# The input norm's weight moves from GpSimd onto ScalarE's and VectorE's splitting of the projection weights

## The chip, the core and the metric

The kernel runs on one core of one Trainium2 chip. Its time is the device time of one execution in microseconds (us); the kernel before took 2455.5 us in the median of three runs (2455.24 to 2462.67). The engines are TensorE (PE; its weight loads are PEld), VectorE (DVE), ScalarE (ACT), GpSimd (POOL) and the DMA queues, of which SP issues most.

## What is computed

One layer of a hybrid encoder step over 1024 prompt frames and 32 sample frames. The part that the change touches is its first: RMSNorm of the input rows, with the weight `ln_in_w`, and one projection.

```
def rmsnorm(x, w):
    y = x * lax.rsqrt(jnp.mean(x * x, axis=-1, keepdims=True) + EPS)
    return y * w

hproj = rmsnorm(x, ln_in_w) @ w_in          # (1056, 2048) @ (2048, 6224)
qkv, z_g, b_g, a_g, cq, ckv, kr, z_m = jnp.split(hproj, points, axis=-1)
qkv, new_conv = causal_short_conv(qkv, conv_buf, w_conv)     # then silu
# ... gated delta rule on q, k, v; latent attention on cq, ckv, kr; gates silu(z_g), silu(z_m)
y = x + jnp.concatenate([o_g, o_m], axis=-1) @ w_out         # and a final rmsnorm
```

## The kernel before

The program runs in stages, one after the other: `project` (the projection, the first 1187 us), `delta_rule`, `attend` and `project_out`. Only `project` is touched.

`project` keeps all 1056 tokens, transposed, in SBUF, as a rounded high part `hn_hi` and the rest `hn_lo`. It goes over 49 tiles of output columns. Tile 0 ("bakr") has 80 columns, all others 128; tiles 1 to 8 are "latent", 9 to 32 "qkv", 33 to 48 "gate". For each tile the weights, 16 blocks of 128 input rows, come by DMA into the one buffer `w_raw` (`load_w`). Then GpSimd multiplies them in place by the norm's weight (`weigh`, L221), ScalarE rounds them into `w_hi` (`high`, L267), VectorE subtracts to get `w_lo` (`low`, L346), and TensorE forms the product (`product`, L460) as three products of parts, hi·hi, hi·lo and lo·hi, over three chunks of 352 tokens: 144 matmuls a tile. `w_hi`, `w_lo` and the accumulators are doubled, `w_raw` is not: `load_w(t)` waits for `low(t-1)`.

Behind a product, VectorE's `move` takes the accumulators out and multiplies by the token's 1/rms (`rstd_b`; L368 for qkv, L372 for the others). For qkv it then runs the four-tap convolution (one L380 and three L383). ScalarE applies SiLU (L290, L294) and issues the store (L299, L301).

Each engine's order is written out in the code. On ScalarE and VectorE, `high(t+1)` and `low(t+1)` stand at the head of step t, so behind the previous tile's `move`, convolution, SiLU and store. Only three tiles differ. `high(0)` stands behind `token_tile(1)`, `high(1)` behind `token_tile(3)`, and `low(0)` and `low(1)` likewise on VectorE. A `token_tile` is the rounding and subtracting of one 128-token tile of x, which TensorE has turned (`turn`, L447); the turns of the later token tiles lie between the matmuls of the first products. Tile 2's `high` and `low` stand behind the `move` of tile 0, while TensorE runs the last third of tile 1 alone.

SP's queue issues `load_x(2)`, `load_w(1)`, `load_x(3)` in this order, so x tile 3 is queued behind a load that waits for `low(0)`.

The 1/rms itself comes late in this start: VectorE's `var` (L397), GpSimd's power of -1/2 (L227, `rstd`), nine VectorE products that put it on a diagonal (`diag`, L401), and TensorE's `spread` (L475), which stands ahead of the third chunk of tiles 0 and 1.

Of the kernel before, what the change touches and what calls it, by code (L numbers as in the profile page):

```python
# [5 lines left out]
F32 = mybir.dt.float32  # L6
F32R = mybir.dt.float32r
ACT = mybir.ActivationFunctionType
AX = mybir.AxisListType

P = 128
# [11 lines left out]
KT = D_MODEL // P  # L23
# [19 lines left out]
R_CONV, R_LN, R_QN, R_KVN, R_GN = 0, 96, 112, 116, 120  # L43
# [56 lines left out]
W_TILES = GATE_FIRST + 2 * HEADS  # L100


def project(nc, a, d, cols, ident, out, g_all, g_hi, g_lo, beta, eg, egl, edl):
# [13 lines left out]
    with ExitStack() as ctx:  # L117
        s = Space(nc, ctx, "proj")
        W = TOKEN_TILES * HEADS
        hn_hi, hn_lo = (s.sb(n, [P, KT, T], F32R) for n in ("hn_hi", "hn_lo"))  # L120
        w_raw = s.sb("w_raw", [P, KT, P])
# [25 lines left out]
                      decays=["alog", "beta", "e", "ln", "g_hi", "eg"], tail=["tails"])  # L147
        DVE = Ledger(s, "dve", start=["ssq", "var", "diag", "zero"], low=["h3", "l0", "l1", "l2", "l3"], lo=["lo"], moved=["e0", "e1", "e2"],
                     conv=["c0", "c1", "c2", "c3"], decays=["v", "neg", "min", "max", "beta1", "beta", "sum", "times", "g", "g_lo"])
        POOL = Ledger(s, "pool", start=["mhalf", "ones", "rstd"], weighed=["w"], state=["state", "tails"], decays=["pad"])  # L150
        rows_in, ident_in, state_in, bakr_in = (s.sem(n) for n in ("rows_in", "ident_in", "state_in", "bakr_in"))
        x_in, stored = ([s.sem(f"{n}{u}") for u in range(2)] for n in ("x_in", "stored"))
        w_in, tails_out = s.sem("w_in"), s.sem("tails_out")
# [3 lines left out]
        size = lambda t: BAKR if t == 0 else P  # L157
        tokens = lambda t: DEC if t == PROMPT_TILES else P
        first_use = lambda t: 16 * (t + 2)

        def stores(t):

# [49 lines left out]
        @block.gpsimd  # L212
        def _(pool):
            POOL.done(pool.memset(mhalf[:], -0.5), 0, "mhalf")
            ACTS.wait(pool, 0, "params")
            POOL.done(pool.memset(ones, 1.0), 0, "ones")

            def weigh(t):
                n = size(t)
                pool.wait_ge(w_in, first_use(t))  # L220
                POOL.done(pool.tensor_tensor(w_raw[:, :, 0:n], w_raw[:, :, 0:n], cols[:, 0, R_LN:R_LN + KT][:, :, None].to_broadcast([P, KT, n]), ALU.mult), t, "w")  # L221

            weigh(0)
            weigh(1)
            DVE.wait(pool, 0, "var")
            POOL.wait(pool, 0, "mhalf")
            POOL.done(pool.tensor_tensor(rstd[:], var[:], mhalf[:], ALU.pow), 0, "rstd")  # L227
            PE.wait(pool, PROMPT_TILES - 1, "xT3")
            ACTS.wait(pool, PROMPT_TILES - 1, "sq")
            POOL.done(pool.memset(ba[:, T:], 0.0), 0, "pad")  # L230
            for t in range(W_TILES):
                if t >= 1 and t + 1 < W_TILES:
                    weigh(t + 1)
                name, j = kind(t)
                if name == "qkv":
                    b = t % 2
                    DVE.wait(pool, j - 2, "c3")
                    DVE.wait(pool, 0, "zero")
                    POOL.done(pool.tensor_copy(pre[:, b, PRE + SEQ:PRE + SAMPLE_AT], cols[:, 1, bass.ds(j, PRE, step=QKV_TILES)]), j, "state")
                    DVE.wait(pool, t, "e2")  # L240
                    for g, first in enumerate((SEQ, ROW - PRE)):
                        last = pool.tensor_copy(tails[:, g, :, j:j + 1].rearrange("p i j -> p (i j)"), pre[:, b, first:first + PRE])  # L242
                    POOL.done(last, j, "tails")

        @block.scalar
        def _(act):
# [15 lines left out]

            def high(t):
                n = size(t)
                POOL.wait(act, t, "w")
                PE.wait(act, t - 2, "p2")
                ACTS.done(act.copy(w_hi[:, t % 2, :, 0:n], w_raw[:, :, 0:n]), t, "hi")  # L267

            def spread(r):
                PE.wait(act, 0, f"rb{r}")  # L270
# [55 lines left out]
        def _(dve):  # L326
# [16 lines left out]
            def low(t):  # L343
                n = size(t)
                ACTS.wait(dve, t, "hi")
                DVE.done(dve.tensor_tensor(w_lo[:, t % 2, :, 0:n], w_raw[:, :, 0:n], w_hi[:, t % 2, :, 0:n].bitcast(F32), ALU.subtract), t, "lo")  # L346

            def move(t):
                name, j = kind(t)
# [1847 lines left out]
```

## Time and profile before

| what | value |
|---|---|
| median of three runs | 2455.5 us |
| the profiled execution | 2460.21 us, its span 2458.4 us |
| TensorE, VectorE, ScalarE, GpSimd busy | 93%, 43%, 30%, 19% of the span |
| mean granted TensorE clock | 0.971 |
| GpSimd's `weigh`, L221 | 49 instructions, 175.6 us |
| ScalarE's `high`, L267 | 49 instructions, 92.9 us |
| VectorE's `low`, L346 | 49 instructions, 111.5 us |
| VectorE's convolution, L383 | 72 instructions, 172.7 us |

The profiled execution lies 4.7 us above the median. A group's mean mixes short and long instances where these differ, so single instances are read from the timeline. Instructions of the same kind overlap: one starts before the record of the last ends, and the spacing of their starts, not the duration of one, is what a row of them costs. The granted clock is 1.0 at 2.4 GHz and 0.5 at 1.2 GHz.

### The profile page before, as it was taken

How to read it: one execution, taken by the hardware profiler on the slowest of the kernel's cores; microseconds unless marked ns; L12 is line 12 of the kernel's file. 1: busy time of each engine (PE TensorE's matmuls, PEld its weight loads, DVE VectorE, ACT ScalarE, POOL GpSimd, SP SyncE). 2: the span in 40 equal slices, each digit the busy share in tenths (PEclk: the TensorE clock that was granted, in tenths of full speed). 3: DMA queues.
4: the chain of work that ended last, by engine and by line, in shares of the span. 5: the costliest groups of instructions: out<-in, count | busy, mean ns of one | idle time of the engine just before them, and what ended most of it. 6: DMA issues, size and time to landing. Idle time of an engine off the chain costs nothing. (4 is left out here: it accounts for less than half of the span.)

```text
span 2458.4 us, 37000 instructions
## 1 busy us (share of the span) xinstructions
PE 2292.6 (93%) x15280; PEld 2230.8 (91%) x15280; DVE 1060.5 (43%) x1738; ACT 745.7 (30%) x1863; POOL 463.1 (19%) x287
## 2 busy tenths in 40 slices
PE   6899999999999999999569999598999998999997
PEld 5899999999999999999469999487989987999997
DVE  3311254554554411111167767464555553333343
ACT  4210101101101111111347775313444443333344
POOL 1111121221221211111234554110000000111111
PEclk8999999999999999999879999799999999999999
DMA  5222122122122221221345542536222209749464
GB/s 167 58 77 70 61 70 79 62 70 78 62 69 79 78 74 61 74 79 44 86 96 123 140 88 70 174 114 188 67 58 85 75 28 304 235 122 286 127 192 122
DMA packets 329748, 257.72 MB, mean 105 GB/s; under 512 B 32573, under 2 KB 308366, under 8 KB 326286
## 3 DMA queue, kind: packets, MB, share of 16 engines
q1 hardware_dynamic: 301774, 219.33, 31.8%
q10 hardware_dynamic: 27808, 36.03, 4.1%
q8 instruction: 122, 2.00, 0.4%
q14 instruction: 44, 0.36, 0.0%
HBM read 192.42 MB, written 62.91 MB: 104 GB/s over the span
## 5 line engine op out<-in xcount | busy, mean ns | idle before, releaser
L460 PE MATMUL proj_acc<-proj_hn_hi,proj_w_hi 128*128 128x352 f32 (+1 forms) x2352 | 762.8, 324 | 7.5 <-DVE proj_hn_lo L341 6.6
L460 PE MATMUL proj_acc<-proj_hn_lo,proj_w_hi 128*128 128x352 f32 (+1 forms) x2352 | 755.1, 321 | 0.0
L460 PE MATMUL proj_acc<-proj_hn_hi,proj_w_lo 128*128 128x352 f32 (+1 forms) x2352 | 754.7, 321 | 0.0
L460 PEld LDWEIGHTS proj_acc<-proj_hn_hi,proj_w_hi 128*128 128x128 f32 (+1 forms) x2352 | 440.2, 187 | 9.1 <-issue 7.1
L460 PEld LDWEIGHTS proj_acc<-proj_hn_lo,proj_w_hi 128*128 128x128 f32 (+1 forms) x2352 | 440.9, 187 | 0.6
L460 PEld LDWEIGHTS proj_acc<-proj_hn_hi,proj_w_lo 128*128 128x128 f32 (+1 forms) x2352 | 439.7, 187 | 0.8
L221 POOL TENSOR_TENSOR proj_w_raw<-proj_w_raw,all_cols 128x2048 f32<-128x2048 f32 (+1 forms) x49 | 175.6, 3584 | 420.2 <-DMA proj_w_raw<-in_w_in 420.2
L372 DVE TENSOR_TENSOR proj_act_out<-proj_acc,proj_rstd_b 128x352 f32<-128x352 f32 (+1 forms) x75 | 39.1, 524 | 364.6 <-PE proj_acc L460 353.4
L346 DVE TENSOR_TENSOR proj_w_lo<-proj_w_raw,proj_w_hi 128x2048 fp32r<-128x2048 f32 (+1 forms) x49 | 111.5, 2276 | 161.6 <-ACT proj_w_hi L267 161.6
L383 DVE SCALAR_TENSOR_TENSOR proj_act_out<-proj_pre,all_cols,proj_act_out 128x1059 f32<-128x1059 f32 x72 | 172.7, 2399 | 2.5
L2063 DVE TENSOR_TENSOR mixo_w_lo<-early_weights,mixo_w_hi 128x2048 fp32r<-128x2048 f32 x47 | 107.7, 2293 | 149.7 <-ACT mixo_w_hi L2023 149.7
L2131 PE MATMUL mixo_acc<-mixo_m_hi,mixo_w_hi 128*128 128x384 f32 (+1 forms) x512 | 167.6, 327 | 3.1 <-DMA mixo_m_lo<-scratch_mix 3.1
L290 ACT ACTIVATE proj_act_out<-proj_act_out 128x1059 f32<-128x1059 f32 x24 | 26.1, 1089 | 474.6 <-DVE proj_act_out L383 474.6
L2131 PE MATMUL mixo_acc<-mixo_m_hi,mixo_w_lo 128*128 128x384 f32 (+1 forms) x512 | 166.2, 325 | 0.0
L2131 PE MATMUL mixo_acc<-mixo_m_lo,mixo_w_hi 128*128 128x384 f32 (+1 forms) x512 | 166.2, 325 | 0.0
L267 ACT CAST proj_w_hi<-proj_w_raw 128x2048 fp32r<-128x2048 f32 (+1 forms) x49 | 92.9, 1895 | 124.2 <-DVE proj_act_out L372 94.2
L368 DVE TENSOR_TENSOR proj_pre<-proj_acc,proj_rstd_b 128x352 f32<-128x352 f32 (+1 forms) x96 | 39.1, 429 | 182.4 <-PE proj_acc L460 179.9
L294 ACT ACTIVATE proj_act_out<-proj_act_out 128x1056 f32<-128x1056 f32 x16 | 17.4, 1087 | 305.0 <-DVE proj_act_out L372 305.0
L242 POOL COPY proj_tails<-proj_pre 128x3 f32<-128x3 f32 x48 | 19.9, 446 | 430.9 <-DVE proj_pre L368 430.9
L2131 PEld LDWEIGHTS mixo_acc<-mixo_m_hi,mixo_w_hi 128*128 128x128 f32 x512 | 96.1, 188 | 3.7 <-issue 3.7
L2131 PEld LDWEIGHTS mixo_acc<-mixo_m_lo,mixo_w_hi 128*128 128x128 f32 x512 | 96.2, 188 | 0.0
L2131 PEld LDWEIGHTS mixo_acc<-mixo_m_hi,mixo_w_lo 128*128 128x128 f32 x512 | 96.1, 188 | 0.0
(297 smaller groups left out, 3993.9 us busy)
## 6 DMA issues: line engine op xcount, KB each, us to landing
proj_w_raw<-in_w_in SPq DMA_DIRECT2D x48, 1024.0 KB, 5.7
early_weights<-in_w_out SPq DMA_DIRECT2D x48, 1024.0 KB, 6.3
scratch_qkv<-proj_act_out ACTq DMA_DIRECT2D x24, 529.5 KB, 2.9
gdn_qkv<-scratch_qkv SPq DMA_DIRECT2D x8, 1536.0 KB, 8.4
gdn_Lrep<-scratch_blocks SPq DMA_DIRECT2D x18, 512.0 KB
scratch_gate<-proj_act_out ACTq DMA_DIRECT2D x16, 528.0 KB, 2.7
mixo_y<-in_x_prompt SPq DMA_DIRECT2D x8, 1024.0 KB, 8.8
out_y_prompt<-mixo_y SPq DMA_DIRECT2D x8, 1024.0 KB, 5.2
```

The costliest lines, as they stand in the source:

```text
L221: POOL.done(pool.tensor_tensor(w_raw[:, :, 0:n], w_raw[:, :, 0:n], cols[:, 0, R_LN:R_LN + KT][:, :, None].to_broadcast([P, KT, n]), ALU.mu ...
L242: last = pool.tensor_copy(tails[:, g, :, j:j + 1].rearrange("p i j -> p (i j)"), pre[:, b, first:first + PRE])
L267: ACTS.done(act.copy(w_hi[:, t % 2, :, 0:n], w_raw[:, :, 0:n]), t, "hi")
L290: ACTS.done(act.activation(act_out[:, b], act_out[:, b], ACT.Silu), j, "silu")
L294: ACTS.done(act.activation(act_out[:, b, 0:T], act_out[:, b, 0:T], ACT.Silu), QKV_TILES + j, "silu")
L346: DVE.done(dve.tensor_tensor(w_lo[:, t % 2, :, 0:n], w_raw[:, :, 0:n], w_hi[:, t % 2, :, 0:n].bitcast(F32), ALU.subtract), t, "lo")
L368: last = dve.tensor_tensor(pre[:, b, first + shift:end + shift], acc[b][c][:, first - NW * c:end - NW * c], rstd_b[:, first:end], ALU.mult)
L372: last = dve.tensor_tensor(act_out[0:n, b, cut(c)], acc[b][c][0:n, 0:NW], rstd_b[0:n, cut(c)], ALU.mult)
L383: DVE.done(dve.scalar_tensor_tensor(y, pre[:, b, n:n + CONV], w[n], y, ALU.mult, ALU.add), j, f"c{n}")
L460: last = pe.matmul(acc[b][c][0:n, 0:NW], w[:, b, k, 0:n], h[:, k, cut(c)], start=(k == 0 and i == 0), stop=(k == KT - 1 and i == 2))
L2063: DVE.done(dve.tensor_tensor(w_lo[:, i % 2], early.tile(i % 2), w_hi[:, i % 2].bitcast(F32), ALU.subtract), i - 1, "lo")
L2131: last = pe.matmul(acc[i % 4][:, 0:n], w[:, i % 2, k], mixed_tile(h, g, k)[:, 0:n], start=(k == 0 and x == 0), stop=(k == KT - 1 and x == 2))
```

## The change

`weigh` and its mark on GpSimd are gone; GpSimd keeps the power, two memsets and the small copies of the convolution's edge rows. `norm(k)` is the column of the norm's weight for block k, one value for each of the 128 partitions. `high` is now sixteen ScalarE copies, one a block, each with that column as its scale, and waits for the DMA itself. `low` is sixteen VectorE instructions, one a block, (raw times the column) minus `w_hi`. The marks `hi` and `lo` are set by the last of each sixteen. SP, TensorE and the rest of the program keep their order.

```
-            def weigh(t):
-                n = size(t)
-                pool.wait_ge(w_in, first_use(t))
-                POOL.done(pool.tensor_tensor(w_raw[:, :, 0:n], w_raw[:, :, 0:n], cols[:, 0, R_LN:R_LN + KT][:, :, None].to_broadcast([P, KT, n]), ALU.mult), t, "w")
-
-            weigh(0)
-            weigh(1)
...
             for t in range(W_TILES):
-                if t >= 1 and t + 1 < W_TILES:
-                    weigh(t + 1)
...
+        norm = lambda k: cols[:, 0, R_LN + k:R_LN + k + 1]
...
             def high(t):
                 n = size(t)
-                POOL.wait(act, t, "w")
+                act.wait_ge(w_in, first_use(t))
                 PE.wait(act, t - 2, "p2")
-                ACTS.done(act.copy(w_hi[:, t % 2, :, 0:n], w_raw[:, :, 0:n]), t, "hi")
+                for k in range(KT):
+                    last = act.activation(w_hi[:, t % 2, k, 0:n], w_raw[:, k, 0:n], ACT.Copy, scale=norm(k))
+                ACTS.done(last, t, "hi")
...
             def low(t):
                 n = size(t)
                 ACTS.wait(dve, t, "hi")
-                DVE.done(dve.tensor_tensor(w_lo[:, t % 2, :, 0:n], w_raw[:, :, 0:n], w_hi[:, t % 2, :, 0:n].bitcast(F32), ALU.subtract), t, "lo")
+                for k in range(KT):
+                    last = dve.scalar_tensor_tensor(w_lo[:, t % 2, k, 0:n], w_raw[:, k, 0:n], norm(k), w_hi[:, t % 2, k, 0:n].bitcast(F32), ALU.mult, ALU.subtract)
+                DVE.done(last, t, "lo")
```

ScalarE at the start, from the sum of squares of token tile 1 to that of token tile 2. Before:

```order
L261 ACTIVATE proj_act_out,proj_ssq<-proj_spare 128x2048
L267 CAST proj_w_hi<-proj_w_raw 128x16x80
L255 CAST proj_hn_hi<-proj_side 128x4x128 x2
L255 CAST proj_hn_hi<-proj_acc 128x4x128
L261 ACTIVATE proj_act_out,proj_ssq<-proj_pre 128x2048
```

After:

```order
L253 ACTIVATE proj_act_out,proj_ssq<-proj_spare 128x2048
L260 ACTIVATE proj_w_hi<-proj_w_raw,all_cols 128x80 x16
L247 CAST proj_hn_hi<-proj_side 128x4x128 x2
L247 CAST proj_hn_hi<-proj_acc 128x4x128
L253 ACTIVATE proj_act_out,proj_ssq<-proj_pre 128x2048
```

`high(0)` keeps its place, and sixteen instructions stand there for one. VectorE behind the diagonal, from the memsets of `pre` (`zero`) over the moves of tiles 0 and 1 with `low(2)` between them. Before:

```order
L401 TENSOR_SCALAR proj_act_out<-all_ident,proj_rstd 32x32
L405 MEMSET proj_pre 128x3 x2
L372 TENSOR_TENSOR proj_act_out<-proj_acc,proj_rstd_b 80x352 x3
L346 TENSOR_TENSOR proj_w_lo<-proj_w_raw,proj_w_hi 128x2048
L372 TENSOR_TENSOR proj_act_out<-proj_acc,proj_rstd_b 128x352 x3
```

After:

```order
L397 TENSOR_SCALAR proj_act_out<-all_ident,proj_rstd 32x32
L401 MEMSET proj_pre 128x3 x2
L368 TENSOR_TENSOR proj_act_out<-proj_acc,proj_rstd_b 80x352 x3
L341 SCALAR_TENSOR_TENSOR proj_w_lo<-proj_w_raw,all_cols,proj_w_hi 128x128 x16
L368 TENSOR_TENSOR proj_act_out<-proj_acc,proj_rstd_b 128x352 x3
```

`low(2)` stays between the two moves, as sixteen instructions that also read the norm's column from `all_cols`. GpSimd from the memset of `ones` on. Before:

```order
L216 MEMSET proj_rows 128x128
L221 ISA
L221 TENSOR_TENSOR proj_w_raw<-proj_w_raw,all_cols 128x16x80
L221 TENSOR_TENSOR proj_w_raw<-proj_w_raw,all_cols 128x2048
L227 TENSOR_TENSOR proj_rstd<-proj_var,proj_mhalf 128x9
L230 MEMSET proj_spare 16x96
L221 TENSOR_TENSOR proj_w_raw<-proj_w_raw,all_cols 128x2048 x9
```

After:

```order
L217 MEMSET proj_rows 128x128
L221 ISA
L221 TENSOR_TENSOR proj_rstd<-proj_var,proj_mhalf 128x9
L224 MEMSET proj_spare 16x96
L231 COPY proj_pre<-all_cols 128x3
```

The two weighings ahead of the power and all behind it are gone; nothing else on GpSimd changes its order.

## Rows read from the trace of the kernel before

**Rows 1.** Busy us by stretch: PE, PEld, DVE, ACT, POOL, granted clock, DMA share, GB/s

```profile
125.00:1187.00 1062.00, 1061.46 (x6683) 1060.90 (x6681) 372.73 (x317) 133.75 (x96) 207.59 (x117) 1.00 0.22 68
705.60:728.50 22.90, 22.90 (x146) 22.90 (x145) 11.95 (x9) 3.00 (x2) 5.58 (x4) 1.00 0.23 70
```

**Rows 2.** Timeline of one qkv tile: start, us, engine and work, idle before

```profile
707.11 3.61 POOL L221 TENSOR_TENSOR proj_w_raw<-proj_w_raw,all_cols 128x2048 f32<-128x2048 f32 x1
...
707.14 7.41 DVE L383 SCALAR_TENSOR_TENSOR proj_act_out<-proj_pre,all_cols,proj_act_out 128x1059 f32<-128x1059 f32 x3
...
718.07 2.29 DVE L346 TENSOR_TENSOR proj_w_lo<-proj_w_raw,proj_w_hi 128x2048 fp32r<-128x2048 f32 x1 [3.52 <-ACT proj_w_hi L267]
```

**Rows 3.** Lines L383 and L401: durations in ns, min/median/max, first and last start

```profile
L383 DVE SCALAR_TENSOR_TENSOR proj_act_out<-proj_pre,all_cols,proj_act_out x72: 1321/1323/4694, 295.2 to 827.7; 128x1059 f32<-128x1059 f32 x72
...
L401 DVE TENSOR_SCALAR proj_act_out<-all_ident,proj_rstd x9: 223/275/3729, 83.9 to 89.0; 128x128 f32<-128x128 f32 x8, 32x32 f32<-32x32 f32 x1
```

**Rows 4.** Timeline around tile 0's weights: ScalarE, VectorE, SP's queue, TensorE

```profile
18.67 1.25 ACT L267 CAST proj_w_hi<-proj_w_raw 128x1280 fp32r<-128x1280 f32 x1
...
20.14 1.48 DVE L346 TENSOR_TENSOR proj_w_lo<-proj_w_raw,proj_w_hi 128x1280 fp32r<-128x1280 f32 x1
...
21.65 0.38 SPq L181 DMA_DIRECT2D proj_w_raw<-in_w_in  x1
...
30.04 1.12 PE L447 MATMUL proj_side<-all_ident,proj_spare 128*128 128x128 f32 x4 [3.26 <-DMA proj_spare<-in_x_prompt]
```

**Rows 5.** Timeline around tile 1's weights: ScalarE, VectorE, TensorE

```profile
38.47 1.89 ACT L267 CAST proj_w_hi<-proj_w_raw 128x2048 fp32r<-128x2048 f32 x1
...
40.95 2.28 DVE L346 TENSOR_TENSOR proj_w_lo<-proj_w_raw,proj_w_hi 128x2048 fp32r<-128x2048 f32 x1
...
43.29 0.43 PE L460 MATMUL proj_acc<-proj_hn_hi,proj_w_hi 128*128 128x352 f32 x1 [0.92 <-DVE proj_w_lo L346]
```

**Rows 6.** Timeline around the diagonal: GpSimd, VectorE, TensorE

```profile
83.98 3.60 POOL L221 TENSOR_TENSOR proj_w_raw<-proj_w_raw,all_cols 128x2048 f32<-128x2048 f32 x1
...
83.94 5.25 DVE L401 TENSOR_SCALAR proj_act_out<-all_ident,proj_rstd 128x128 f32<-128x128 f32 x9 [1.92 <-POOL proj_rstd L227]
...
89.29 3.57 PE L475 MATMUL proj_side<-proj_act_out,proj_rows 128*128 128x128 f32 x16 [7.79 <-DVE proj_pre L405]
```

**Rows 7.** Timeline around tile 2's weights: ScalarE, VectorE, TensorE's first matmul of tile 2

```profile
102.21 1.91 ACT L267 CAST proj_w_hi<-proj_w_raw 128x2048 fp32r<-128x2048 f32 x1 [1.11 <-DVE proj_act_out L372]
...
104.15 2.29 DVE L346 TENSOR_TENSOR proj_w_lo<-proj_w_raw,proj_w_hi 128x2048 fp32r<-128x2048 f32 x1 [2.43 <-ACT proj_w_hi L267]
...
108.54 0.32 PE L460 MATMUL proj_acc<-proj_hn_hi,proj_w_hi 128*128 128x352 f32 x1
```

**Rows 8.** Timeline: instructions of the two new kinds, eight in a row, elsewhere

```profile
1218.21 2.45 ACT L801 ACTIVATE gdn_dLb<-gdn_dL,gdn_nlam 128x128 f32<-128x128 f32 x8 [2.57 <-DVE gdn_nlam L866]
...
1271.62 2.15 DVE L912 SCALAR_TENSOR_TENSOR gdn_R<-gdn_b,gdn_nle,gdn_R 128x128 f32<-128x128 f32 x8
```

**Rows 9.** Lines L801 and L912, durations in ns as in the third group

```profile
L801 ACT ACTIVATE gdn_dLb<-gdn_dL,gdn_nlam x72: 384/566/602, 1218.2 to 1484.9; 128x128 f32<-128x128 f32 x72
...
L912 DVE SCALAR_TENSOR_TENSOR gdn_R<-gdn_b,gdn_nle,gdn_R x72: 340/343/351, 1271.6 to 1535.2; 128x128 f32<-128x128 f32 x72
```

**Rows 10.** Timeline: small ScalarE copies and VectorE subtractions with no pointer operand

```profile
7.87 0.26 ACT L248 COPY all_cols<-proj_side 128x121 f32<-128x121 f32 x1 [5.86 <-PE proj_side L437]
8.03 0.23 ACT L249 COPY all_cols<-proj_side 128x72 f32<-128x72 f32 x1
...
81.06 0.48 DVE L341 TENSOR_TENSOR proj_hn_lo<-proj_side,proj_hn_hi 128x128 fp32r<-128x128 f32 x2
```

**Rows 11.** Busy us by stretch, as in the first group, after short and long TensorE waits

```profile
43.00:45.00 2.00, 1.71 (x12) 1.69 (x13) 0.24 (x1) 0.01 (x1) 0.00 (x0) 1.00 0.01 4
57.00:63.00 6.00, 5.61 (x28) 5.11 (x29) 0.24 (x1) 1.11 (x2) 0.00 (x0) 0.72 0.32 134
```

**Rows 12.** Timeline: the TensorE wait that the second of these stretches follows

```profile
57.39 0.36 PE L460 MATMUL proj_acc<-proj_hn_hi,proj_w_hi 128*80 128x352 f32 x1 [2.79 <-DVE proj_hn_lo L341]
```

More of the change, by code:

```diff
@@ L149, in project @@
                      conv=["c0", "c1", "c2", "c3"], decays=["v", "neg", "min", "max", "beta1", "beta", "sum", "times", "g", "g_lo"])
-        POOL = Ledger(s, "pool", start=["mhalf", "ones", "rstd"], weighed=["w"], state=["state", "tails"], decays=["pad"])
+        POOL = Ledger(s, "pool", start=["mhalf", "ones", "rstd"], state=["state", "tails"], decays=["pad"])
         rows_in, ident_in, state_in, bakr_in = (s.sem(n) for n in ("rows_in", "ident_in", "state_in", "bakr_in"))
```

## The prediction

> **What bounds the kernel now.** I read the busy time by stretch first, then TensorE's waits, then the start instant by instant. From 125 to 1187 us TensorE is busy in 1061.46 of 1062 us at clock 1.00, and a tile takes 22.9 us in which VectorE works 12 and ScalarE 3 [rows 1]. So over 46 of the 49 tiles the preparation of the weights is hidden, and whatever makes it cheaper gains nothing there; the first question is whether it stays hidden. The second is the start, where TensorE does wait: for the load behind tile 0's `low` [rows 4], for tile 1's `low` [rows 5] and, longest, for the diagonal [rows 6]. There every step of the weights stands on the path or within a few us of it.
>
> **What sixteen instructions cost.** Both new kinds run elsewhere in this program, eight in a row at 128x128 with a pointer operand: ScalarE's scaled copy takes 2.45 us for eight, VectorE's three-operand instruction 2.15 [rows 8]. Two such eights, less 0.1 for the overlap where they join, are 4.8 and 4.2 us. The steps they replace take 1.89 and 2.28 [rows 5]. So `high` grows by 2.9 us and `low` by 1.9, and as `low` waits for the last of `high`, the pair grows by 4.8. Tile 0's blocks have 80 columns, 48 fewer. From 1280 to 2048 elements a copy grows by 0.64 us and a subtraction by 0.80 [rows 4, 5], 0.83 and 1.04 ns an element, so sixteen small ones are cheaper by 0.6 and 0.8: 4.2 and 3.4 us.
>
> The rows differ from the new instructions in details: ScalarE's writes plain and not rounded floats, VectorE's reads one operand from PSUM. The cheap end is the spacing without a pointer operand, 0.16 us from one copy's start to the next, and 0.48 us for two subtractions [rows 10]: 2.7 and 3.8 us for sixteen. The dear end is no overlap at all, 0.384 and 0.343 us each [rows 9]: 6.1 and 5.5. I take the rows of eight, since they have kind, size and pointer right.
>
> A rule speaks here against many small instructions. The Trainium skill, "VectorE: DVE Perf Modes", section "The TRN2 errata — SBUF-src ops pay a fixed extra latency per instruction", says that a VectorE or ScalarE instruction on SBUF pays a fixed cost each time and advises tiles of 512 elements or more; its table gives VectorE 58 cycles plus one an element. By that figure a VectorE instruction of 128 would be 0.19 us, an estimate, the sixteen 3.1 and the whole sum below about 3.3 us smaller; the row of eight has 0.27 each, and the row decides. The rule's direction agrees with it, since one instruction of 2048 elements costs 2.28 us there and sixteen of 128 cost 4.2.
>
> **Steady tiles.** In a qkv tile GpSimd's weighing starts with the convolution, and the first of VectorE's three long instructions then lasts 4.69 us where an undisturbed one lasts 1.32 [rows 2, 3]: the three take 7.41 us and not 4. Without the weighing the convolution ends 3.4 us earlier, and SiLU, store and `high` behind it on ScalarE start 3.4 us earlier. Then the pair takes 4.8 us more. `low` ended at 720.36; it will end 1.4 us later, at 721.8, and the next product starts at 728.5 [rows 1, 2]. Nothing waits: 0 us. Latent and gate tiles have no convolution in front, so `low` starts over 7 us earlier in the tile, and 4.8 us more is hidden there too. The next load starts when `low` ends and loses a wait for GpSimd of 3.6 us [rows 2]; it has nearly a tile for that.
>
> **Tile 0.** `high(0)` starts at 18.67, when ScalarE is free, not when the weights are there, so dropping GpSimd's step ahead of it gains nothing (its row shows no idle time in front). It will end at 22.9 and `low(0)` at 26.3 instead of 21.62 [rows 4]: 4.7 us. Behind `low(0)` wait SP's load of tile 1's weights, issued at 21.65, and the x tile queued behind that load, for which TensorE waits until 30.04; on VectorE the whole of token tile 2 stands behind it as well. All of it moves by **+4.7**.
>
> **Tile 1.** `high(1)` then starts at 43.2, ends at 48.0, and `low(1)` ends at 52.2, where it ended at 43.23 [rows 5]: 9.0 us later, of which 4.7 is carried. TensorE waited only 0.92 us for it and will wait 5.1. **+4.3**.
>
> **The clock behind these waits.** After a TensorE wait of 2.79 us [rows 12] the granted clock was 0.72 over the next 6 us, part of it at 1.2 GHz; after the wait of 0.92 it stayed at 1.00 [rows 11]. 0.28 of 6 us is 1.7 us of work lost. A wait of 5.1 us at tile 1 should pay the same: **+1.7**.
>
> **The diagonal.** GpSimd's weighing of tile 2 starts at 83.98, in the middle of VectorE's nine products for the diagonal. One of them lasts 3.73 us where the median is 0.28 [rows 3, 6]. TensorE waits for them, 7.79 us in all [rows 6]. Without the weighing the nine take 1.8 and not 5.25 us: **-3.45**. The power on GpSimd ahead of it keeps its time. The wait stays above 4 us, so I leave the clock after it as it was.
>
> **Tile 2.** `high(2)` starts behind the move of tile 0 at 102.21; its pair ended at 106.44, 2.1 us ahead of TensorE's first matmul of tile 2 at 108.54 [rows 7]. That cover is gone: 102.21 + 4.8 + 4.2 is 111.2, and TensorE waits 2.7 us. **+2.7**, and as the wait is as long as the one of 2.79 us, **+1.7** for the clock. Tile 3 has a whole tile again.
>
> **Sum.** 4.7 + 4.3 + 1.7 - 3.45 + 2.7 + 1.7 = 11.7 us. On the profiled execution, 2460.2 us, that is 2472; the median before is 4.7 us lower, so the forecast is 2455.5 + 11.7, about **2467 us**. Nothing behind `project` changes. The measurement of this kernel can tell about 0.3% from no change, 7.4 us; the forecast is beyond that, though not by much.
>
> **Rivals.**
> - *The small instructions overlap better, and the kernel is not slower.* At the cheap end (2.7 and 3.8 us; for tile 0, 0.6 and 0.8 less, as above) `low(0)` ends at 23.8, +2.2; `low(1)` at 47.2, another +1.8, after a wait of 2.6 us; `low(2)` at 108.7, +0.2. With the diagonal's -3.45 the sum lies between +0.7 and +2.4, depending on the clock at tile 1: 2457 us. It decides once the spacings lie below some 0.25 us on ScalarE and 0.22 on VectorE, where my sum falls under 7.4. For it speaks the row without pointers, against it the rows of eight.
> - *They do not overlap at all.* With 6.1 and 5.5 us (5.5 and 4.7 for tile 0) the terms are 7.3, 6.9, 1.7, -3.45, 5.3 and 1.7, together 19.5: 2475 us. A steady tile still hides it, since `low` ends 4.0 us later with 8.1 to spare. Against it speaks that eight in a row take 2.45 and 2.15 us [rows 8], not the 3.07 and 2.74 of eight such durations.
> - *The steady qkv tiles become bound.* `high` and `low` together would have to pass 9.0 + 6.7 = 15.7 us, 0.49 an instruction. At 0.55 each the pair takes 17.6, and 24 tiles wait 1.9 us each: 46 us more and past 2510. No row supports such a spacing.
> - *Faster.* The only gain on the path is the diagonal's, 3.45 us, and with its clock loss gone another 1.7. Even if the pairs cost nothing, that does not reach 7.4 us. It would need a faster product, and the matmuls run at clock 1.00 without a gap as it is.
>
> **How the numbers follow.** I give the forecast 0.66, the cheap rival 0.19, the dear one 0.09, bound steady tiles 0.03, a gain 0.03. Of the forecast's own case a small part, with one clock loss missing and spacings a little lower, falls inside 7.4 us. So slower 0.70, same 0.27, faster 0.03. The range for 8 in 10 reaches from the cheap rival's lower end, 2456, to just past the dear one, 2476.
>
> **What will show it.** In the changed profile: sixteen scaled copies in about 4.8 us and sixteen VectorE instructions in about 4.2; TensorE's first turn behind tile 0 near 34.7; a wait of about 5 us for `low` at tile 1 and one near 2.7 at tile 2, with the lower clock behind them; a wait for the diagonal near 4.3 and no VectorE instruction of 3.7 us in it; three convolution instructions of 1.32 us each; and from tile 3 on a TensorE without gaps at 22.9 us a tile. A gap in the steady tiles, or a pair of steps under 7 us together, would make the prediction wrong.

## The result and the profile after

The changed kernel takes 2473.51 us (median of 4 runs, 2470.85 to 2475.5), the kernel before 2457.58 beside it (4 runs, 2455.24 to 2462.67). The ratio is 1.0055, with a 95% interval of 1.0042 to 1.0068: slower by 0.55%, about 13.5 us. The two medians lie further apart, 15.9 us; the ratio fits a time before of some 2460 us, which the kernel before has in the 25 runs beside the experiments (2473.51/2460.09). The profiled execution of the changed kernel took 2475.5 us, span 2473.7; that of before 2460.2, span 2458.4.

| | before | after |
|---|---|---|
| busy GpSimd, us | 463.1 | 265.1 |
| busy ScalarE, us | 745.7 | 887.0 |
| busy VectorE, us | 1060.5 | 1070.1 |
| last copy of `project` starts at, us | 1188.3 | 1200.8 |
| from there to the end of the span, us | 1270.1 | 1272.9 |

So 12.5 of the 15.3 us between the two spans are in `project`. Its last copy, in the timeline of before and of the changed kernel (columns as explained below):

```profile
1188.31 0.37 ACT L321 COPY proj_rows<-proj_side 72x256 f32<-72x256 f32 x1 [0.40 <-ACT proj_act_out L294]
...
1200.83 0.37 ACT L315 COPY proj_rows<-proj_side 72x256 f32<-72x256 f32 x1 [0.40 <-ACT proj_act_out L288]
```

Next the two lines on VectorE that GpSimd no longer holds up, as durations in ns (min/median/max), answering [rows 3]:

```profile
L379 DVE SCALAR_TENSOR_TENSOR proj_act_out<-proj_pre,all_cols,proj_act_out x72: 1321/1323/1325, 307.7 to 836.8; 128x1059 f32<-128x1059 f32 x72
...
L397 DVE TENSOR_SCALAR proj_act_out<-all_ident,proj_rstd x9: 223/281/286, 94.2 to 95.8; 128x128 f32<-128x128 f32 x8, 32x32 f32<-32x32 f32 x1
```

The long ones of 4694 and 3729 ns are gone. The convolution's 72 instructions take 95.2 us in place of 172.7, and none of it shows in the time.

The timeline of the changed kernel (start, us, engine, line, operation, tiles, how many, and in brackets the idle time before and what ended it), in the order of the prediction: tile 0, tile 1, the next two places where TensorE can be compared, the diagonal, tile 2. These rows answer [rows 4 to 7] and [rows 12].

```profile
18.80 4.13 ACT L260 ACTIVATE proj_w_hi<-proj_w_raw,all_cols 128x80 fp32r<-128x80 f32 x16
...
22.96 3.49 DVE L341 SCALAR_TENSOR_TENSOR proj_w_lo<-proj_w_raw,all_cols,proj_w_hi 128x80 fp32r<-128x80 f32 x16 [2.77 <-ACT proj_w_hi L260]
...
34.89 1.11 PE L443 MATMUL proj_side<-all_ident,proj_spare 128*128 128x128 f32 x4 [3.29 <-DMA proj_spare<-in_x_prompt]
...
43.91 4.78 ACT L260 ACTIVATE proj_w_hi<-proj_w_raw,all_cols 128x128 fp32r<-128x128 f32 x16
...
48.72 4.29 DVE L341 SCALAR_TENSOR_TENSOR proj_w_lo<-proj_w_raw,all_cols,proj_w_hi 128x128 fp32r<-128x128 f32 x16 [2.23 <-ACT proj_w_hi L260]
...
53.07 0.66 PE L456 MATMUL proj_acc<-proj_hn_hi,proj_w_hi 128*128 128x352 f32 x1 [5.24 <-DVE proj_w_lo L341]
...
69.27 0.36 PE L456 MATMUL proj_acc<-proj_hn_hi,proj_w_hi 128*80 128x352 f32 x1 [2.79 <-DVE proj_hn_lo L335]
...
77.49 0.63 PE L443 MATMUL proj_side<-all_ident,proj_spare 128*128 128x128 f32 x4 [0.51 <-DVE proj_hn_lo L335]
...
94.23 1.79 DVE L397 TENSOR_SCALAR proj_act_out<-all_ident,proj_rstd 128x128 f32<-128x128 f32 x9 [1.92 <-POOL proj_rstd L221]
...
96.13 3.75 PE L471 MATMUL proj_side<-proj_act_out,proj_rows 128*128 128x128 f32 x16 [4.33 <-DVE proj_pre L401]
...
110.32 4.79 ACT L260 ACTIVATE proj_w_hi<-proj_w_raw,all_cols 128x128 fp32r<-128x128 f32 x16 [1.12 <-DVE proj_act_out L368]
...
115.15 4.29 DVE L341 SCALAR_TENSOR_TENSOR proj_w_lo<-proj_w_raw,all_cols,proj_w_hi 128x128 fp32r<-128x128 f32 x16 [5.33 <-ACT proj_w_hi L260]
...
119.50 0.66 PE L456 MATMUL proj_acc<-proj_hn_hi,proj_w_hi 128*128 128x352 f32 x1 [2.69 <-DVE proj_w_lo L341]
```

Every wait that was forecast stands there at nearly its size: 5.24 us for tile 1, 4.33 for the diagonal, 2.69 for tile 2. What the clock did behind them is in the busy time by stretch (columns as in [rows 1]; the granted clock is the third number from the right, 1.00 for 2.4 GHz and 0.50 for 1.2):

```profile
35.00:39.00 4.00, 4.00 (x16) 3.58 (x17) 0.00 (x0) 0.58 (x1) 0.00 (x0) 0.50 0.34 139
39.00:43.00 4.00, 4.00 (x25) 3.67 (x24) 0.00 (x0) 2.06 (x3) 0.00 (x0) 0.79 0.00 0
...
53.00:57.00 4.00, 3.93 (x14) 3.87 (x15) 0.01 (x1) 0.92 (x2) 0.00 (x0) 0.50 0.00 0
57.00:63.00 6.00, 5.49 (x36) 5.18 (x36) 3.08 (x5) 2.39 (x4) 0.00 (x0) 0.94 0.50 169
...
69.00:75.00 6.00, 5.73 (x40) 5.40 (x41) 0.12 (x1) 1.99 (x4) 0.00 (x0) 1.00 0.31 128
94.00:98.00 4.00, 1.87 (x9) 1.90 (x10) 1.81 (x11) 0.00 (x0) 0.50 (x3) 0.66 0.02 4
98.00:102.00 4.00, 4.00 (x17) 3.69 (x17) 0.95 (x2) 1.17 (x2) 0.00 (x0) 0.50 0.00 0
102.00:106.00 4.00, 4.00 (x26) 3.67 (x25) 0.00 (x0) 0.00 (x0) 0.00 (x0) 0.99 0.00 0
...
120.00:124.00 4.00, 4.00 (x19) 4.00 (x18) 0.74 (x2) 0.00 (x0) 0.00 (x0) 0.68 0.83 220
125.00:1199.00 1074.00, 1073.98 (x6762) 1073.42 (x6760) 382.72 (x1010) 268.20 (x786) 22.57 (x71) 1.00 0.23 68
```

The last row answers [rows 1]: from 125 us on TensorE has no gap, with sixteen small instructions on ScalarE and sixteen on VectorE in every tile. For the diagonal the kernel before shows this in the same view; its TensorE resumed at 89.29 [rows 6]:

```profile
86.00:90.00 4.00, 0.71 (x3) 0.74 (x4) 3.20 (x11) 0.00 (x0) 1.58 (x1) 0.50 0.00 0
...
93.00:97.00 4.00, 4.00 (x27) 3.69 (x26) 0.95 (x2) 0.48 (x1) 0.00 (x0) 1.00 0.01 2
```

There the clock was back to 1.00 from 93 us, under 4 us after TensorE resumed. In the changed kernel TensorE resumes at 96.13 and runs at 0.50 until 102, some 6 us.

The same places subtracted from those of before give where the 12.5 us come from:

| step | lateness against before, us | new in this step |
|---|---|---|
| TensorE's turn behind tile 0 (34.89, was 30.04) | 4.85 | +4.85 |
| `high(1)` starts (43.91, was 38.47) | 5.44 | +0.59, lower clock lasting longer behind that wait |
| TensorE resumes on tile 1 (53.07, was 43.29) | 9.78 | +4.34, the pair |
| turn at 77.49 (was 67.19) | 10.30 | +0.52, clock |
| TensorE resumes on the diagonal (96.13, was 89.29) | 6.84 | -3.46 |
| `high(2)` starts (110.32, was 102.21) | 8.11 | +1.27, clock |
| last copy of `project` (1200.8, was 1188.3) | 12.5 | +4.4, pair of tile 2 and clock |

### The profile page after: what moved, and what is told of

Its sections match the earlier page's. It is cut to its first block and busy times, and to the rows that moved or that the text cites. A ratio compares the mean times of both kernels' runs of the same rounds, so it can differ in the third digit from the quotient of the medians.

```text
span 2473.7 us, 38421 instructions
## 1 busy us (share of the span) xinstructions
PE 2298.5 (93%) x15280; PEld 2237.7 (90%) x15280; DVE 1070.1 (43%) x2473; ACT 887.0 (36%) x2598; POOL 265.1 (11%) x238
## 5 line engine op out<-in xcount | busy, mean ns | idle before, releaser
L341 DVE SCALAR_TENSOR_TENSOR proj_w_lo<-proj_w_raw,all_cols,proj_w_hi 128x128 fp32r<-128x128 f32 (+1 forms) x784 | 209.5, 344 | 301.7 <-ACT proj_w_hi L260 301.7
L260 ACT ACTIVATE proj_w_hi<-proj_w_raw,all_cols 128x128 fp32r<-128x128 f32 (+1 forms) x784 | 234.2, 388 | 111.8 <-DVE proj_act_out L368 82.3
L379 DVE SCALAR_TENSOR_TENSOR proj_act_out<-proj_pre,all_cols,proj_act_out 128x1059 f32<-128x1059 f32 x72 | 95.2, 1323 | 2.5
L2038 ACT COPY mixo_yT<-mixo_acc 128x384 f32<-128x384 f32 (+1 forms) x48 | 21.7, 453 | 206.8 <-PE mixo_acc L2127 206.8
```

The costliest lines, as they stand in the source:

```text
L260: last = act.activation(w_hi[:, t % 2, k, 0:n], w_raw[:, k, 0:n], ACT.Copy, scale=norm(k))
L341: last = dve.scalar_tensor_tensor(w_lo[:, t % 2, k, 0:n], w_raw[:, k, 0:n], norm(k), w_hi[:, t % 2, k, 0:n].bitcast(F32), ALU.mult, ALU.su ...
L379: DVE.done(dve.scalar_tensor_tensor(y, pre[:, b, n:n + CONV], w[n], y, ALU.mult, ALU.add), j, f"c{n}")
```

## The experiments

Two theories stood at the start. *Theory:* the loss is in tiles 0 to 2 alone, 11 to 13 us of longer pairs and lower clock, less what the diagonal gains; steady tiles are free. *Rival:* the small instructions cost something everywhere (in every tile, or later), or it is another property of them than number and order.

**Tiles 0 to 2 prepared as before, the rest as after.** Against the changed kernel:

```
+            for t in range(3):
+                n = size(t)
+                pool.wait_ge(w_in, first_use(t))
+                POOL.done(pool.tensor_tensor(w_raw[:, :, 0:n], ..., ALU.mult), t, "w")
             DVE.wait(pool, 0, "var")
...
 def high(t):
+                if t < 3:
+                    POOL.wait(act, t, "w")
+                    PE.wait(act, t - 2, "p2")
+                    ACTS.done(act.copy(w_hi[:, t % 2, :, 0:n], w_raw[:, :, 0:n]), t, "hi")
+                    return
...
 def low(t):
+                if t < 3:
+                    DVE.done(dve.tensor_tensor(w_lo[...], w_raw[...], w_hi[...], ALU.subtract), t, "lo")
+                    return
```

> Tiles 0, 1 and 2 prepared as before (GpSimd's weighing, one ScalarE cast, one VectorE subtraction), with tile 2's weighing ahead of the power; tiles 3 to 48 as in the changed kernel. Theory (the whole loss is in the first three tiles, the other 46 are hidden): no wait for VectorE's low part at tiles 1 and 2 beyond before's 0.9 us, the diagonal's nine products in 1.8 us, TensorE without gaps from tile 3 on, and a time 3.5 us under the kernel before, ratio 0.9986, about 16 us under the changed kernel. Rival (the sixteen-instruction steps of the 46 steady tiles, or their 1,380 additional instructions, cost something, or later stages lose by the change): it stays 3 us or more above the kernel before.

Measured: 2455.3 us (8 runs) beside 2460.09, ratio 0.9978, interval 0.9969 to 0.9988. TensorE's waits, summed over `project` (us in total, times, longest), are those of a kernel without the loss:

```profile
PE proj_side L483 <- DVE proj_pre L413: 4.3, 1, 4.3
...
PE proj_acc L468 <- DVE proj_w_lo L350: 0.9, 1, 0.9
```

With 46 of 49 tiles in the new form the kernel is a little faster than before. From the start of `high(2)` to the last copy of `project` it takes 1086.5 us (96.86 to 1183.4), before took 1086.1 (102.21 to 1188.3), and the next experiment, whose steady tiles are those of before, 1086.5 as well: nothing for 46 tiles. The rival on steady tiles falls; the whole loss is in three tiles, and the diagonal's gain remains.

**The diagonal alone.** The kernel before, with GpSimd's weighing of tile 2 moved ahead of its power, so that it is over before the diagonal:

```
             weigh(0)
             weigh(1)
+            weigh(2)
             DVE.wait(pool, 0, "var")
...
-                if t >= 1 and t + 1 < W_TILES:
+                if t >= 2 and t + 1 < W_TILES:
                     weigh(t + 1)
```

> The kernel before with one edit: GpSimd weighs tile 2 ahead of the power, not behind it. Theory (VectorE's long diagonal instruction is only GpSimd's weighing beside it): no VectorE product of the diagonal longer than 0.3 us, nine in 1.8 us, TensorE's wait for it 4.3 us where it was 7.8, time 3.5 us lower, ratio 0.9986. Rival (the collision only moves: the weighing, now near 73 to 77 us, holds up VectorE's token tiles there): a VectorE instruction of 2 us or more near 75 us, and between 0 and 3.5 us of gain left.

Measured: 2457.57 (11 runs), ratio 0.9991, interval 0.9983 to 1.0: 2.5 us under before in the medians, where 3.5 were expected. Its timeline, first the turn behind tile 0, then the weighing that was moved and VectorE's work beside it, then the diagonal:

```profile
28.34 1.12 PE L448 MATMUL proj_side<-all_ident,proj_spare 128*128 128x128 f32 x4 [0.46 <-DMA proj_spare<-in_x_prompt]
...
70.83 3.62 POOL L221 TENSOR_TENSOR proj_w_raw<-proj_w_raw,all_cols 128x2048 f32<-128x2048 f32 x1 [41.36 <-DMA proj_w_raw<-in_w_in]
...
71.68 1.28 DVE L342 TENSOR_TENSOR proj_hn_lo<-proj_side,proj_hn_hi 128x512 fp32r<-128x512 f32 x2
...
81.53 1.79 DVE L402 TENSOR_SCALAR proj_act_out<-all_ident,proj_rstd 128x128 f32<-128x128 f32 x9 [1.92 <-POOL proj_rstd L228]
...
83.43 3.75 PE L476 MATMUL proj_side<-proj_act_out,proj_rows 128*128 128x128 f32 x16 [4.33 <-DVE proj_pre L406]
...
97.60 1.91 ACT L268 CAST proj_w_hi<-proj_w_raw 128x2048 fp32r<-128x2048 f32 x1 [1.11 <-DVE proj_act_out L373]
```

and its busy time behind it:

```profile
82.00:86.00 4.00, 2.57 (x12) 2.60 (x13) 1.34 (x10) 0.49 (x1) 0.00 (x0) 0.57 0.01 4
86.00:90.00 4.00, 4.00 (x18) 3.62 (x18) 0.95 (x2) 0.68 (x2) 0.00 (x0) 0.57 0.01 2
90.00:94.00 4.00, 4.00 (x27) 3.71 (x26) 0.00 (x0) 0.00 (x0) 0.00 (x0) 1.00 0.00 0
```

The nine instructions are shorter by 3.46 us (1.79 in place of 5.25), and the wait of 7.8 is 4.33. From the diagonal's start to `high(2)` it takes 16.07 us and not 18.27, so only 2.2 us are kept. The other 1.25 are lost to a clock of 0.57 that now lies over TensorE's work instead of over its wait. This is the changed kernel's +1.27, seen without any of the new instructions. The rival, that the collision only moves, fails: beside the weighing, now from 70.83 to 74.45, VectorE's subtractions take 1.28 us for two, as in the kernel before with GpSimd idle (74.08). These read one operand from PSUM; so not every VectorE instruction is held up by GpSimd. The first row is for later: up to there the code is that of before, whose same turn started at 30.04 [rows 4]. Executions differ at the start by up to 1.7 us, and the profiles of before, of the changed kernel and of its versions with block marks and with filled waits are of the late sort.

**GpSimd beside the diagonal, nothing else.** The changed kernel, with two GpSimd multiplications of 1024 elements beside the nine products, on the dead half of the buffer whose other half the products are written to, to see whether GpSimd's instruction or its work on the weights holds VectorE up:

```
+            ACTS.wait(pool, PROMPT_TILES, "sq")
+            unused = act_out[:, 0, 0:1024].rearrange("p (k n) -> p k n", k=KT)
+            for i in range(2):
+                POOL.done(pool.tensor_tensor(unused, unused, cols[...], ALU.mult), 0, f"idle{i}")
+                POOL.wait(pool, 0, f"idle{i}")
             PE.wait(pool, PROMPT_TILES - 1, "xT3")
...
                         ACTS.wait(dve, PROMPT_TILES, "sq")
+                        POOL.wait(dve, 0, "idle1")
```

> The changed kernel with GpSimd work put back beside the diagonal: two multiplications of 1024 elements each on a tile that is dead by then, behind the power, so with nothing of the weights in it. Theory (VectorE is held up by GpSimd's instruction itself, whatever it works on): one or two VectorE products of the diagonal last about 1.8 us or more, the nine take 5.2 to 5.5 us where they took 1.8, TensorE's wait for them goes from 4.3 back to 7.8 us. Rival (before it was the weights' tile or their column that both engines wanted): the nine stay at 1.8 and the wait at 4.3 us.

Its timeline:

```profile
93.05 3.94 POOL L225 TENSOR_TENSOR proj_act_out<-proj_act_out,all_cols 128x1024 f32<-128x1024 f32 x2
93.12 5.07 DVE L403 TENSOR_SCALAR proj_act_out<-all_ident,proj_rstd 128x128 f32<-128x128 f32 x9 [1.92 <-POOL proj_rstd L221]
...
98.29 3.75 PE L477 MATMUL proj_side<-proj_act_out,proj_rows 128*128 128x128 f32 x16 [7.61 <-DVE proj_pre L407]
```

The diagonal goes from 1.79 back to 5.07 us and TensorE's wait from 4.33 to 7.61; the longest of the nine lasts 1.92 us, about as long as one of the two multiplications. A GpSimd instruction on data that VectorE doesn't touch is enough. The whole took 2476.33 us in one run. The Trainium skill, "SBUF — State Buffer", section "Terms", says of the port pair that VectorE and GpSimd share that it is held for the full instruction and that "the loser **fully blocks**"; the rows agree.

**The same number of instructions without the pointer operand.** The changed kernel with sixteen plain copies and sixteen subtractions. On VectorE this takes away two things at once, the pointer operand and the multiplication by it:

```
-                    last = act.activation(w_hi[...], w_raw[:, k, 0:n], ACT.Copy, scale=norm(k))
+                    last = act.activation(w_hi[...], w_raw[:, k, 0:n], ACT.Copy)
...
-                    last = dve.scalar_tensor_tensor(w_lo[...], w_raw[:, k, 0:n], norm(k), w_hi[...], ALU.mult, ALU.subtract)
+                    last = dve.tensor_tensor(w_lo[...], w_raw[:, k, 0:n], w_hi[...], ALU.subtract)
```

> The changed kernel without the norm's weight: sixteen plain ScalarE copies and sixteen VectorE subtractions, no instruction with a pointer operand; the multiplication by the norm's weight is left out. Theory of the cheap end (a pointer operand is what makes a small instruction dear): spacings of 0.16 to 0.20 us on ScalarE and 0.20 to 0.24 on VectorE, sixteen in 2.7 to 3.3 and 3.3 to 3.8 us, so the wait at tile 1 falls from 5.2 to about 2.5 us and that at tile 2 from 2.8 to at most 0.3. Rival (the cost is one of each instruction, pointer or not): sixteen stay at 4.8 and 4.3 us, and the waits at 5.2 and 2.8.

The timeline of tile 1, and TensorE's waits for `low` up to 130 us (us in total, times, longest):

```profile
39.52 3.29 ACT L260 ACTIVATE proj_w_hi<-proj_w_raw 128x128 fp32r<-128x128 f32 x16
...
42.84 3.33 DVE L341 TENSOR_TENSOR proj_w_lo<-proj_w_raw,proj_w_hi 128x128 fp32r<-128x128 f32 x16 [0.75 <-ACT proj_w_hi L260]
...
PE proj_acc L456 <- DVE proj_w_lo L341: 2.8, 1, 2.8
```

Sixteen copies take 3.29 us in place of 4.78, so the pointer costs (4.78 - 3.29)/16 = 0.093 us each; sixteen subtractions take 3.33 and not 4.29, 0.06 us each for the pointer and the second operation together. TensorE waits 2.8 us at tile 1 in place of 5.24, and not at tile 2, as the theory had it. The 0.16 us a copy that the cheap end of the prediction took from [rows 10] was too low: its two copies, from PSUM, didn't tell the spacing of these sixteen from SBUF, which is 0.20. `project` ended at 1189.6, 11.2 us earlier than in the changed kernel, in an execution of the early sort (`high(0)` starts at 17.68 and not 18.80); so the edit itself gives back some 10 of the 12.5 us. The 2.4 that are left are not the price of the number alone, since the diagonal's gain, 2.2 us by the second experiment, lies in them: without it they would be some 4.6. One run of the whole took 2464.57. The Trainium skill, "ScalarE: Activation LUTs", section "What ACT_TABLE_LOAD costs", says that each pointer operand adds about 93 ns to a ScalarE instruction, and that such instructions in a row overlap by as much; the rows agree with both (0.093 us for the pointer, and 0.387 us for one instruction that is followed by the next after 0.293).

**A mark for each block.** The changed kernel, with VectorE waiting for one of ScalarE's copies at a time in place of the last of sixteen:

```
-                    last = act.activation(...)
-                ACTS.done(last, t, "hi")
+                    ACTS.done(act.activation(...), t, f"hi{k}")
...
-                ACTS.wait(dve, t, "hi")
                 for k in range(KT):
+                    ACTS.wait(dve, t, f"hi{k}")
```

> The changed kernel with a mark behind each of ScalarE's sixteen blocks, so that VectorE's block k starts when ScalarE's block k is there and the pair overlaps. Theory (the loss is the length of the pair, 4.8 + 4.3 us one behind the other): the pair takes about 5.1 us; tile 0's low part ends 3.4 us earlier than in the changed kernel, tile 1's another 4.0 us, tile 2's is there in time (its wait of 2.8 and the lower clock of 1.6 gone): some 11 us under the changed kernel, ratio to before about 1.001. Rival (the marks themselves slow the blocks, or each VectorE block then pays its unoverlapped 0.34 us and a wait): the pair stays above 8 us and the time within 3 us of the changed kernel, 1.005.

Measured: 2462.99 (10 runs), ratio 1.0012, interval 1.0003 to 1.0021. The timeline of tile 1 and tile 2:

```profile
41.21 4.78 ACT L260 ACTIVATE proj_w_hi<-proj_w_raw,all_cols 128x128 fp32r<-128x128 f32 x16
...
43.70 4.28 DVE L340 SCALAR_TENSOR_TENSOR proj_w_lo<-proj_w_raw,all_cols,proj_w_hi 128x128 fp32r<-128x128 f32 x16
...
48.04 0.52 PE L455 MATMUL proj_acc<-proj_hn_hi,proj_w_hi 128*128 128x352 f32 x1 [2.90 <-DVE proj_w_lo L340]
...
104.49 4.80 ACT L260 ACTIVATE proj_w_hi<-proj_w_raw,all_cols 128x128 fp32r<-128x128 f32 x16 [1.11 <-DVE proj_act_out L367]
...
104.93 4.75 DVE L340 SCALAR_TENSOR_TENSOR proj_w_lo<-proj_w_raw,all_cols,proj_w_hi 128x128 fp32r<-128x128 f32 x16 [0.93 <-ACT proj_w_hi L260]
```

The instructions cost the same, but `high` and `low` of tile 2 lie over one another, 5.2 us together and not 9.1; TensorE waits 2.90 us at tile 1 and not at all at tile 2. `project` ends at 1191.0, 9.8 us earlier than in the changed kernel. Here the start does not differ in sort. So nearly four fifths of the 12.5 us go when `low` no longer waits for the last of `high`, with the clock behind the waits that this makes, though no instruction is cheaper. This can't be added to the 10 us of the experiment above: both edits shorten the same pairs, and their sum would be more than the whole loss, 14.7 us without the diagonal's gain. Ahead of tile 2 the overlap is less than was expected. At tile 1 `high` starts at 41.21 and `low` only at 43.70, when VectorE is done with token tile 3, so the pair takes 6.8 us and not 5.1, and TensorE resumes 5.0 us earlier than in the changed kernel where 7.4 were expected.

**The waits filled.** What the clock costs is told apart from what the waits cost by giving TensorE work that nobody reads while it waits. First in the changed kernel, ahead of tile 1 (30 matmuls), the diagonal (24) and tile 2 (15):

```
+FILL = {1: 30, 2: 15}
...
+                if c == 0 and t in FILL:
...
+                        for i in range(FILL[t]):
+                            pe.matmul(acc[b][c][...], hn_hi[...], hn_hi[...], start=True, stop=True)
                 DVE.wait(pe, t, "lo")
...
                 if r == 0:
+                    DVE.wait(pe, PROMPT_TILES, "l3")
+                    for i in range(24):
+                        pe.matmul(acc[1][2][:, 0:NW], hn_hi[...], hn_hi[...], start=True, stop=True)
...
-                    DVE.wait(pe, PROMPT_TILES, "l3")
```

> The changed kernel with matmuls whose result is never read on TensorE while it waits: 30 ahead of tile 1, 24 ahead of the spread, 15 ahead of tile 2. The waits keep their ends. Theory (of the 12.5 us by which the projection ended later, the lower clock behind the waits is a part of its own): granted clock 1.00 behind the waits at tile 1, the diagonal and tile 2; the first matmuls of tile 1's first chunk at full speed, 2.1 us less, of which the next wait, for token tile 5, may take 1.7 back; some 3 us less behind the diagonal; 1.6 us less behind tile 2: the projection ends 5 to 6.5 us earlier than in the changed kernel, ratio to before about 1.003. Rival (the time behind a wait is lost to something else, as the accumulators or the weight loads): no change, 1.0055.

Measured: 2468.1 (4 runs), ratio 1.0039, interval 1.0023 to 1.0054; `project` ends at 1194.5, 6.3 us earlier than in the changed kernel. The start of `high(1)`, ahead of the first filled wait:

```profile
42.65 4.79 ACT L261 ACTIVATE proj_w_hi<-proj_w_raw,all_cols 128x128 fp32r<-128x128 f32 x16
```

and the busy time by stretch:

```profile
40.00:60.00 20.00, 18.49 (x124) 16.91 (x122) 10.46 (x26) 11.79 (x26) 0.00 (x0) 1.00 0.29 102
...
66.00:72.00 6.00, 6.00 (x34) 5.51 (x35) 0.00 (x0) 1.18 (x2) 0.00 (x0) 0.77 0.23 98
82.00:125.00 43.00, 41.86 (x266) 39.34 (x265) 12.85 (x44) 12.62 (x38) 2.11 (x3) 1.00 0.17 51
```

The weights' steps are as long as in the changed kernel. 1.26 of the 6.3 us lay there before any of the fillers (42.65, not 43.91); the other 5.0 come with the fillers, so they were the lower clock in the changed kernel. They are not all the change's, since the diagonal had a lower clock before too. Part of the fall is not gone but moved: the wait of 2.79 us that is left empty is now followed by 0.77.

**A version of the kernel before that is faster than both.** The kernel with the early weighing (the second experiment), and the same 24 unread matmuls ahead of the diagonal:

```
                 if r == 0:
+                    DVE.wait(pe, PROMPT_TILES, "l3")
+                    for i in range(24):
+                        pe.matmul(acc[1][2][:, 0:NW], hn_hi[...], hn_hi[...], start=True, stop=True)
                     POOL.wait(pe, 0, "ones")
                     DVE.wait(pe, 0, "diag")
-                    DVE.wait(pe, PROMPT_TILES, "l3")
```

> As the kernel before with tile 2's weighing ahead of the power, and with 24 matmuls, whose result is never read, on TensorE while it waits for the diagonal. Theory (the lower clock behind that wait comes from TensorE standing still): granted clock 1.00 from 82 to 96 us where it was 0.50 from 86 to 93, some 1.9 us less for the spread and the first matmuls behind it; together with the diagonal 5.4 us under the kernel before, ratio 0.9978. Rival (the clock falls all the same, or the added matmuls hold up the spread): no gain over the version without them, ratio 0.9986 or above.

Measured: 2451.18 (5 runs), ratio 0.996, interval 0.9946 to 0.9973. The timeline:

```profile
80.11 4.18 PE L471 MATMUL proj_acc<-proj_hn_hi 128*128 128x352 f32 x24 [0.49 <-DVE proj_hn_lo L342]
...
82.05 1.80 DVE L402 TENSOR_SCALAR proj_act_out<-all_ident,proj_rstd 128x128 f32<-128x128 f32 x9 [1.92 <-POOL proj_rstd L228]
...
95.43 1.91 ACT L268 CAST proj_w_hi<-proj_w_raw 128x2048 fp32r<-128x2048 f32 x1 [1.12 <-DVE proj_act_out L373]
```

and its busy time behind it:

```profile
86.00:90.00 4.00, 4.00 (x27) 3.70 (x26) 0.95 (x2) 0.59 (x1) 0.00 (x0) 1.00 0.01 2
```

From the diagonal's start to `high(2)` it takes 13.38 us: 2.7 less than with the early weighing alone, 4.9 less than before. `project` ends at 1182.0, 6.3 us earlier than before, of which 1.4 are the start. Even with the start the 6.3 us would make a ratio of only 0.9974; the rest of the measured 0.996 lies in later stages whose code is the same.

**All early waits filled.** The same, with unread matmuls ahead of the first product (24), the turn of token tile 3 (8) and the second chunk of tile 0 (17) as well:

```
+FILL = {(0, 0): 24, (0, 1): 17}
...
+                if t == 3 and q == 0:
+                    for i in range(8):
+                        pe.matmul(acc[1][0][:, 0:2 * P], hn_hi[...], hn_hi[...], start=True, stop=True)
...
+                for i in range(FILL.get((t, c), 0)):
+                    pe.matmul(acc[b][c][:, 0:2 * P], hn_hi[...], hn_hi[...], start=True, stop=True)
```

> The kernel before with tile 2's weighing ahead of the power and unread matmuls in all of TensorE's longer waits at the start: 24 ahead of the first product, 8 ahead of x tile 3, 17 ahead of tile 0's second chunk, 24 ahead of the spread. Theory (each fall of the clock behind a wait is a loss of its own that filling takes away): clock 1.00 from 25 us to the end of the projection, another 3 us under the version that fills the wait for the diagonal alone, ratio to before about 0.995. Rival (the clock is at its lower level at 25 us whatever TensorE did, and the added matmuls then run at half speed and push the first product back): slower than that version by 1 to 3 us.

Measured: 2452.7 (7 runs), ratio 0.9968, interval 0.9957 to 0.9979. `project` ends at 1178.7, 3.3 us earlier still and 9.6 earlier than in the kernel before, of which some 1.4 are the start; the granted clock:

```profile
34.00:125.00 91.00, 86.75 (x566) 82.19 (x565) 29.68 (x55) 27.17 (x34) 12.76 (x5) 1.00 0.30 91
```

The stretch gains what was expected, the whole does not: the stages behind `project` took 1267.4 us here and 1263.7 in the run with the fewer fillers. The two can't be told apart in the total time.

## Why the prediction was right, and which terms were not

- **The sizes that the sum rests on held.** Sixteen copies took 4.78 us (forecast 4.8) and sixteen fused instructions 4.29 (4.2), with 80 columns 4.13 and 3.49 (4.2 and 3.4). The rows of eight with pointer operand in another stage were the right source; 0.293 and 0.263 us from one to the next follow from (4.78 - 0.387)/15 and (4.29 - 0.344)/15, with 0.387 and 0.344 the durations of one.
- **The Trainium skill's figure.** By the Trainium skill, "VectorE: DVE Perf Modes", section "The TRN2 errata — SBUF-src ops pay a fixed extra latency per instruction", one instruction would have been 0.19 us, an estimate; measured 0.263 from one to the next, and 0.20 for the plain subtraction without the pointer operand. The row was right to decide, and that section's advice against small instructions agrees with the time.
- **Tile 0**, forecast +4.7: +4.85, of which 0.12 lay there from the very first matmul of the execution.
- **Tile 1**, forecast +4.3: the pair gave 4.34. Another 0.59 came before it, which the sum hadn't: the lower clock behind tile 0's wait lasted longer in this execution (0.79 over 39 to 43, where before had 0.94 over its 34 to 38). It varies with the execution: from this turn to `high(1)` the changed kernel took 9.0 us, and the same code 7.85 in the run with filled waits and 9.2 in the one with GpSimd beside the diagonal.
- **The clock at tile 1**, forecast +1.7: this term was mis-sized, net +0.52. The loss itself was there and larger (0.50 over 4 us and 0.94 over 6, 2.4 us of work, of which 2.1 show: from TensorE's resuming to the end of its next long wait it took 16.20 us in place of 14.10). But that wait, of 2.79 us, which had been followed by 0.72 before [rows 11], was now followed by 1.00, and 1.6 us came back. The prediction added a loss without asking what the next one would then do.
- **The diagonal**, forecast -3.45: -3.46. The weighing had begun with the nine products (83.98, they at 83.94 [rows 6]) and not in their middle, which changes nothing in the term. **The clock behind it**, forecast 0: this step failed, +1.27. "The wait stays above 4 us, so I leave the clock after it as it was" takes the loss for a matter of whether, while it is one of when: with a shorter wait more of the time at 1.2 GHz falls on work. The early weighing alone shows it with 1.25.
- **Tile 2**, forecast +2.7 and +1.7: the wait is 2.69, both together +4.4.
- **Steady tiles**, forecast 0: 0, by the first two experiments and the last row of the changed kernel's stretches.
- **The sum** in `project` was 11.7 and is 12.5. That it is so close is in part luck: two wrong clock terms, -1.2 and +1.3, cancelled; what remains is tile 0's share and the 0.59. The forecast of 2467 us is 6.5 below the measured 2473.5: 2.1 because the median before was 2455.5 in three runs and is 2457.6 in four, 0.8 in `project`, and the rest from behind `project` and from the scatter of the runs. The two profiled executions differ by 2.8 us behind `project`, in code that is the same. There the kernels of this study took 1263.7 to 1273.1 us without an order that follows their edits, so I don't put it down to the change; where it comes from stays open.
- **The rivals.** The cheap one is nearly what the kernel without pointer operands shows, 3.29 and 3.33 us for sixteen; with them it falls. The dear one is refuted by 4.78 and 4.29 for sixteen, and bound steady tiles by the stretch without a gap. That 2473.5 stands near the dear rival's 2475 isn't its mechanism.

## What to carry to other kernels

A large instruction that is split into small ones must be priced by rows of small ones of the same kind, in a row and with the same operands: 0.09 us less in each of sixteen copies and 0.06 in each of sixteen VectorE instructions gave back some 10 us. When a producer and its consumer are split into the same blocks, hand over block by block: that alone gave back 9.8 us, in part the same ones. And here a wait of TensorE that became 3.46 us shorter was worth 2.2, since more of the lower clock behind it then lay over work; filling the wait with matmuls that nobody reads gave another 2.7.

## What the runs showed of the hardware

- A wait of 2.79 us was followed by a clock of 0.72 over 6 us in the kernel before and in the one without pointer operands, of 0.77 in the one with filled waits, and by 1.00 in the changed kernel and in the one with block marks: the same wait cost 0 to 1.7 us, so that such a term can't be carried from one kernel to its neighbour. What decides it wasn't settled.
- A VectorE instruction of 0.28 us lasted 3.73 beside a GpSimd instruction, and the nine of the diagonal 5.07 instead of 1.79 beside two that had nothing to do with their data. Two VectorE subtractions with an operand from PSUM kept their 1.28 us beside a GpSimd instruction of 3.62.
- A pointer operand costs 0.093 us in a small ScalarE copy. A small VectorE instruction with a pointer operand and a second operation costs 0.06 us more than one with neither; the runs don't tell the two apart.
